# A fused hybrid encoder layer on 8 cores: peer_v gathered by a list of distinct experts made on the chip, instead of once for every token and pick

## The diff under test

GpSimd gathers all 64 chunks of peer_u first and then 64 chunks of peer_v. A chunk of peer_v no longer holds one row for each of 128 (token, pick) pairs but up to 128 distinct experts of the core; a list of experts, one slot each, is made while the dots of peer_u go on (ScalarE makes one-hot matrices, TensorE counts and looks up, VectorE ranks). Slots that hold no expert get the index 16384, which lies outside the table, and the gather leaves them out. After the last dot, a 128x64 weight matrix for each chunk is made from the gates and activations, and TensorE multiplies it with the chunk's rows. The gathers have 9 buffers in place of 15. The g2 pieces of w_ada go behind w_q, four before the list, four while it is made, and eight among the chunks of peer_v; four pieces of g1 go ahead of the first w_in pieces. The row of w_ada's product is now added to the bias by VectorE for all 128 partitions at once, with a stationary operand of 32 columns in place of 1.

```diff
+EARLY = 4
+
+
+def g1_pieces(i):
+
+    return EARLY + i * (KD - EARLY) // (KD // 2), EARLY + (i + 1) * (KD - EARLY) // (KD // 2)
...
+LOADS = (ada_loads("sc1") + ada_loads("sh1") + ada_loads("g1", 0, EARLY) + chunk_loads("q0") + key_loads() + ada_loads("sc2") + pair_loads("o0", "o1")
          + ada_loads("sh2") + pair_loads("v0", "v1") + quad_loads("hin0", "hin1", "gc0", "gc1") + pair_loads("gb0", "gb1")
-         + pair_loads("out0", "out2") + pair_loads("out1", "out3") + ada_loads("g2", 0, 8) + pair_loads("wq0", "wq2")
-         + pair_loads("wq1", "wq3") + ada_loads("g2", 8))
+         + pair_loads("out0", "out2") + pair_loads("out1", "out3") + pair_loads("wq0", "wq2") + pair_loads("wq1", "wq3")
+         + ada_loads("g2"))
 LOAD = {name: n for n, name in enumerate(LOADS)}
 SLOTS = 14
 JOINS = {0: list(range(8)), LOAD[("hin0", 0)]: [8, 9, 10, 11], LOAD[("gb0", 0)]: [12, 13]}
-LEAVES = {LOAD[("wq1", 0)]: 4}
+HOT_SLOTS, G2_SLOTS = (12, 13), (8, 9, 10)
+ONLY = {LOAD[("g2", 0)]: list(G2_SLOTS)}
...
+GROUP, LOOK = 8, 4
+BANK |= {"ids": 0, "m": 5, "base": 6, "slots": 6, "wt": 2, "g2r0": 0, "g2r1": 1, "y0": 5, "y1": 6, "fold_z2": 0}
+BANK |= {f"ht{i}": 1 + i % 4 for i in range(OWN // LOOK)}
+BANK |= {f"look{i}": i % 5 for i in range(OWN // LOOK)}
+BANK |= {f"w{i}": (3 + i) % 5 for i in range(OWN // GROUP)}
...
-LEAD = 6
-
-
-def u_lead(j):
-    return max(1, LEAD - max(0, j - PICKS // 4) // 4)
-
-
-GATHERS = []
-for _j in range(PICKS):
-    GATHERS.append(("u", _j))
-    while sum(table == "v" for table, _ in GATHERS) < _j + 1 - u_lead(_j):
-        GATHERS.append(("v", sum(table == "v" for table, _ in GATHERS)))
-GATHERS += [("v", _j) for _j in range(sum(table == "v" for table, _ in GATHERS), PICKS)]
+CHUNKS = PICKS
+BATCH = 16
+GATHERS = [("u", j) for j in range(PICKS)] + [("v", c) for c in range(CHUNKS)]
 GATHER = {name: n for n, name in enumerate(GATHERS)}
-G_SLOTS = 15
-DIAGS = 8
+G_SLOTS = 9
+AT_RANK, AT_LOOK, AT_SLOT, AT_HOT, AT_INDEX = 30, 33, 49, 51, 61
+G2_CHUNKS = {3 + 5 * i: 8 + i for i in range(8)}
...
+                if table == "u":
+                    pool.indirect_dma_start(gathered[s][:, :], None, pu_d[:, :],
+                                            bass.IndirectOffsetOnAxis(ap=expert[:, j:j + 1], axis=0)
+                                            ).then_inc(gathered_in[s], 16)
+                else:
+                    if j == 0:
+                        pool.wait_ge(index_made, 1)
+                    pool.indirect_dma_start(gathered[s][:, :], None, pv_d[:, :],
+                                            bass.IndirectOffsetOnAxis(ap=index[:, j:j + 1], axis=0),
+                                            bounds_check=last_expert, oob_is_err=False).then_inc(gathered_in[s], 16)
...
+            def one_hot(dst, minus, first, n, sem_made):
+
+                for t in range(n):
+                    order.mark(act.activation(dst[:, t, :], iota[:, :], ACT.Abs, bias=minus[:, first + t:first + t + 1]))
+                order.settle()
+                order.link(act.activation(dst[:, :, :], dst[:, :, :], ACT.Relu, scale=-1.0, bias=1.0))
+                act.sem_inc(sem_made, 1)
+
...
+            ready("ids")
+            order.link(act.activation(minus_id[:, :, :], bank("ids")[:, 0:2 * OWN].rearrange("p (s t) -> p s t", s=2), ACT.Copy,
+                                      scale=-1.0))
+            act.sem_inc(bank_free[BANK["ids"]], 1)
+            per_batch = BATCH // GROUP
+            for b in range(OWN // BATCH):
+                if b >= 2:
+                    act.wait_ge(m_added, per_batch * (b - 1))
+                one_hot(hot[b % 2], minus_id[:, 0, :], b * BATCH, BATCH, hot1_made)
+                for i in range(per_batch):
+                    if b:
+                        act.wait_ge(m_added, per_batch * (b - 1) + i + 1)
+                    one_hot(hot2[i], minus_id[:, 1, :], b * BATCH + i * GROUP, GROUP, hot2_made)
+                for i in range(BATCH // LOOK):
+                    copied(f"ht{b * BATCH // LOOK + i}", hot_t_kept, hot_t[b][:, i * LOOK:(i + 1) * LOOK, :],
+                           bank(f"ht{b * BATCH // LOOK + i}").rearrange("p (t n) -> p t n", t=LOOK))
+            act.wait_ge(counted, 1)
+            for g in range(OWN // GROUP):
+                if g >= 2:
+                    act.wait_ge(looked, (g - 1) * GROUP // LOOK)
+                one_hot(hot2[g % 2], minus_id[:, 1, :], g * GROUP, GROUP, hot2_made)
+            act.wait_ge(slot_made, 1)
+            for b in range(OWN // BATCH):
+                one_hot(hot[b], minus_p, b * BATCH, BATCH, hot_p_made)
+
+            act.wait_ge(dotted, PICKS)
+            act.activation(acts[:, :], dots[:, :], ACT.Gelu).then_inc(acted, 1)
+            for g in range(OWN // GROUP):
+                copied(f"w{g}", w_kept, w_slot[:, :, g * GROUP:(g + 1) * GROUP].rearrange("p c t -> p t c"),
+                       bank(f"w{g}").rearrange("p (t c) -> p t c", t=GROUP))
+            kept_row("g2r", row_kept["g2"], g2_row)
...
+            def ada_row(v):
+                dve.wait_ge(mods_in, 16 * 2 * NC)
+                dve.wait_ge(ada_done, ADA.index(v) + 1)
+                row = mods[:, ADA.index(v), :]
+                dve.tensor_tensor(row, ps[:, ADA_BANK, :], row, ALU.add).then_inc(row_made, 1)
...
+            def rank_experts():
+
+                ready("m")
+                order.link(dve.tensor_scalar(chosen[:, :], bank("m")[:, 0:NK], 1.0, None, ALU.min))
+                dve.sem_inc(bank_free[BANK["m"]], 1)
+                order.link(dve.tensor_tensor_scan(rank[:, :], chosen[:, :], chosen[:, :], 0.0, ALU.add, ALU.max))
+                dve.sem_inc(counted, 1)
+                ready("base")
+                order.link(dve.tensor_copy(base_rank[:, :], bank("base")[:, 0:1]))
+                dve.sem_inc(bank_free[BANK["base"]], 1)
+                order.link(dve.tensor_scalar(rank[:, :], rank[:, :], base_rank[:, 0:1], -1.0, ALU.add, ALU.add))
+                dve.sem_inc(rank_made, 1)
...
+            def look_up(g):
+
+                ready(f"look{g}")
+                per = GROUP // LOOK
+                dve.wait_ge(hot2_made, OWN // GROUP + g // per + 1)
+                for i in range(LOOK):
+                    t = g * LOOK + i
+                    order.mark(dve.scalar_tensor_tensor(junk[:, :], bank(f"look{g}")[:, i * NK:(i + 1) * NK], 1.0,
+                                                        hot2[g // per % 2][:, g % per * LOOK + i, :], ALU.mult, ALU.mult,
+                                                        accum_out=rank_t[:, t:t + 1]))
+                    order.settle()
+                dve.sem_inc(bank_free[BANK[f"look{g}"]], 1)
+                dve.sem_inc(looked, 1)
...
+            def one_of_chunks(g):
+                return (iota[:, 0:CHUNKS].unsqueeze(1).to_broadcast([P, GROUP, CHUNKS]),
+                        c_t[:, g * GROUP:(g + 1) * GROUP].unsqueeze(2).to_broadcast([P, GROUP, CHUNKS]))
+
+            def hot_experts(g):
+
+                if g >= 4:
+                    dve.wait_ge(hot_e_used, g - 3)
+                e = hot_e[g % 4]
+                order.link(dve.tensor_tensor(e[:, :, CHUNKS:], *one_of_chunks(g), ALU.is_equal))
+                order.link(dve.tensor_tensor(e[:, :, 0:CHUNKS], e[:, :, CHUNKS:],
+                                             e_t[:, g * GROUP:(g + 1) * GROUP].unsqueeze(2).to_broadcast([P, GROUP, CHUNKS]),
+                                             ALU.mult))
+                dve.sem_inc(hot_e_made, 1)
+
+            def list_experts():
+
+                ready("slots")
+                n, e, none = (index_f[:, i, :] for i in range(3))
+                order.mark(dve.tensor_scalar(n, bank("slots")[:, CHUNKS:2 * CHUNKS], 1.0, None, ALU.max))
+                order.mark(dve.tensor_scalar(none, bank("slots")[:, CHUNKS:2 * CHUNKS], 0.0, float(NE), ALU.is_equal, ALU.mult))
+                order.settle()
+                order.link(dve.reciprocal(n, n))
+                order.link(dve.scalar_tensor_tensor(e, bank("slots")[:, 0:CHUNKS], -1.0, n, ALU.mult, ALU.mult))
+                dve.sem_inc(bank_free[BANK["slots"]], 1)
+                order.link(dve.tensor_scalar(e, e, ROUND, None, ALU.add))
+                order.link(dve.tensor_scalar(e, e, -ROUND, None, ALU.add))
+                order.link(dve.tensor_tensor(e, e, none, ALU.add))
+                order.link(dve.tensor_copy(index[:, :], e))
+                dve.sem_inc(index_made, 1)
...
+            for j in range(PICKS):
+                take_dot(j)
+                if j == AT_RANK:
+                    rank_experts()
+                if 0 <= j - AT_LOOK < OWN // LOOK:
+                    look_up(j - AT_LOOK)
+                if j == AT_SLOT:
+                    place()
+                if 0 <= j - AT_HOT < OWN // GROUP:
+                    hot_experts(j - AT_HOT)
+                if j == AT_INDEX:
+                    list_experts()
+
+            dve.wait_ge(acted, 1)
```

(159 more changed lines are left out.)

168 lines of the change are left out of this document (86 added, 82 removed).

## What the kernel has to compute

```python
mod = silu(c) @ w_ada + b_ada                     # (1, 12288)
sh1, sc1, g1, sh2, sc2, g2 = split(mod, 6)        # 2048 each
u = LN(x) * (1 + sc1) + sh1
y = hybrid_mixer(u, w_in, ..., w_out)             # short conv + mLSTM, both directions
x = LN_1(ALPHA * x + g1 * y)
u = LN(x) * (1 + sc2) + sh2
# PEER: 8 heads, each picks 16 of 128*128 experts for every token
qh = (u @ wq).reshape(T, 8, 2, 128)
scores = einsum('thpd,hpnd->thpn', qh, subkeys)
top_s, top_i = top_k(scores, 16)                  # per head and side
best_s, best_c = top_k(all 16*16 sums of the two sides, 16)
expert = i1 * 128 + i2                            # (T, 8, 16)
gate = softmax(best_s)
act = gelu(einsum('pd,phkd->phk', u, peer_u[expert]))
y = einsum('phk,phkd->pd', gate * act, peer_v[expert])
x = LN_2(ALPHA * x + g2 * y)
```

## The kernel as it stood

| what | value |
|---|---|
| time, median of 3 runs | 1001.68 us (999.68 to 1001.68) |
| the profiled execution's own time | 1000.37 us |
| its span in the profile (slowest core) | 998.8 us |
| spans of the 8 cores | 993.5 to 998.8 us |
| busy: PE, PEld, DVE, ACT, POOL | 67%, 25%, 27%, 16%, 19% |
| moved by DMA | 327.10 MB, mean 327 GB/s |
| of it in the gathers' queue (q0) | 134.23 MB, 18560 packets |

### Profiler output for the unedited kernel

How to read it: one execution, slowest core, us unless ns; L and a number is a source line. 1 busy time by engine, 2 the same in 40 slices (tenths; PEclk the granted TensorE clock), 3 DMA queues, 4 the chain that set the end, 5 groups by cost and what they waited for, 6 DMA issues and landing times.

```text
span 998.8 us, 8887 instructions; the slowest of 8 cores (993.5 to 998.8 us)
## 1 busy us (share of the span) xinstructions
PE 670.3 (67%) x2904; PEld 246.5 (25%) x2904; DVE 266.4 (27%) x416; ACT 156.9 (16%) x348; POOL 187.2 (19%) x161
## 2 busy tenths in 40 slices
PE   0667678799889879988677734645555655555553
PEld 0313044356445532222223201111111111111111
DVE  4100003103041010011121685333323233333334
ACT  0620053111011110110021113111111111111110
POOL 4000000000000000000000215654454443435300
PEclk9977558579898879987869855665656667566566
DMA  8999987999999999999999999999999999999992
GB/s 265 347 335 345 335 294 250 325 350 345 327 344 336 338 345 336 338 343 341 338 342 340 332 342 345 332 339 337 338 332 344 344 332 337 337 346 329 331 346 95
DMA packets 46438, 327.10 MB, mean 327 GB/s; under 512 B 5977, under 2 KB 5977, under 8 KB 6771
## 3 DMA queue, kind: packets, MB, share of 16 engines
q1 hardware_dynamic: 26157, 189.56, 56.0%
q0 software_dynamic: 18560, 134.23, 39.5%
q10 hardware_dynamic: 1676, 2.75, 0.9%
HBM read 325.99 MB, written 0.52 MB: 327 GB/s over the span
## 4 chain that ended last, share of the span: by engine, by line
DMA 64%; PE 26%; issue 3%; DVE 2%; SPq 2%; ACT 1%; POOL 1%; ACTq 0%; DVEq 0%; POOLq 0%
DMA gathered<-peer_v,expert 32%; DMA slot<-w_ada 18%; DMA slot<-w_in 7%; PE ps L949 5%; PE ps L1018 4%; PE ps L1159 3%; DMA slot<-w_q 3%; PE ps L1238 3%; DMA slot<-w_out 3%; PE ps L1111 2%; SPq L394 2%; PE ps L997 2%; PE ps L971 1%; PE ps L1073 1%; PE ps L1100 1%
## 5 line engine op out<-in xcount | busy, mean ns | idle before, releaser
L1238 PE MATMUL ps<-gathered,diag 128*64 128x512 f32 x512 | 210.3, 969 | 161.6 <-DMA gathered<-peer_v,expert 161.6
L450 POOL DMA_INDIRECT gathered<-peer_u,expert x64 | 93.6, 1463 | 674.9 <-DVEq L871 541.2
L879 DVE SCALAR_TENSOR_TENSOR gathered<-gathered,u_twice 128x2048 f32<-128x2048 f32 x64 | 146.7, 2292 | 239.9 <-DMA gathered<-peer_u,expert 237.4
L949 PE MATMUL ps<-slot,cond 128*1 128x512 f32 x768 | 131.7, 803 | 96.0 <-DMA slot<-w_ada 96.0
L1238 PEld LDWEIGHTS ps<-gathered,diag 128*64 128x64 f32 x512 | 51.5, 197 | 320.9 <-issue 320.8
L450 POOL DMA_INDIRECT gathered<-peer_v,expert x64 | 82.6, 1291 | 76.5 <-PE ps L1238 43.6
L949 PEld LDWEIGHTS ps<-slot,cond 128*1 128x1 f32 x768 | 15.8, 85 | 183.2 <-issue 182.3
L600 ACT ACTIVATE acts<-dots 128x1 f32<-128x1 f32 x64 | 13.0, 203 | 303.6 <-DVEq L882 303.4
L1018 PE MATMUL ps<-slot,y_t 128*64 128x512 f32 x128 | 35.0, 708 | 11.5 <-DVEq L799 6.7
L1018 PE MATMUL ps<-slot,u_t 128*64 128x512 f32 x128 | 32.2, 651 | 9.0 <-DMA slot<-w_q 9.0
L997 PE MATMUL ps<-slot,u_own 128*64 128x512 f32 x128 | 32.6, 632 | 4.7 <-DMA slot<-w_in 4.7
(11 more groups left out here) (228 smaller groups left out, 449.7 us busy)
## 6 DMA issues: line engine op xcount, KB each, us to landing
slot<-w_ada SPq DMA_DIRECT2D x96, 1024.0 KB, 21.5
slot<-w_in SPq DMA_DIRECT2D x44, 1024.0 KB, 22.8
slot<-w_out SPq DMA_DIRECT2D x16, 1024.0 KB, 29.7
slot<-w_q SPq DMA_DIRECT2D x16, 1024.0 KB, 28.5
xn<-x_nat SPq DMA_DIRECT2D x4, 1024.0 KB, 13.3
slot<-w_kt SPq DMA_DIRECT2D x4, 1024.0 KB, 16.7
sk_t<-subkeys ACTq DMA_DIRECT2D x1, 1024.0 KB, 11.2
gathered<-peer_u,expert POOLq DMA_INDIRECT x64, 41.8
```

Source lines behind the costliest of these rows:

```text
L450: pool.indirect_dma_start(gathered[s][:, :], None, (pu_d if table == "u" else pv_d)[:, :], bass.IndirectOffsetOnAxis(ap=expert[:, j:j + 1] ...
L879: order.link(dve.scalar_tensor_tensor(gathered[s][:, :], gathered[s][:, :], 1.0, u2_twice[:, :], ALU.mult, ALU.mult, accum_out=dots[:, j:j ...
L949: mm = pe.matmul(ps[32 * c:32 * c + 1, ADA_BANK, :], cond[:, k:k + 1], w[:, c, :], start=k == 0, stop=k == KD - 1)
L1238: mm = pe.matmul(outs[c], diag[:, j % DIAGS, :], gathered[s][:, c * CH:(c + 1) * CH], start=j == 0, stop=j == PICKS - 1)
```

## Timing with the edit

The edit cost 2.0% of the run time.

The change makes the kernel slower: 1020.21 us (median of 9 runs, 1017.51 to 1027.36) against 1000.94 us before (10 runs), a ratio of 1.0199 with a 95% interval of 1.0177 to 1.0222. The prediction was 952 us, with 925 to 998 as its range.

What follows compares the result with a forecast made beforehand. The prediction took DMA to bound the whole span: 1001.7 - 72 (bytes saved) + 7 (idle DMA in the dots) + 5 (weight matrices) + 10 (not meshing) = 952 us, range 925 to 998 us.

Steps and rivals of the forecast that it cites:

- The bytes saved: peer_v gathers: about 5300 distinct experts for 8192 picks leave 43 MB of 67.1, saving some 24 MB or 72 us.
- VectorE and ScalarE work for the list, mostly hidden: Among the peer_u dots: list work mostly fits in VectorE's idle time; 7 us of idle DMA allowed.
- The weight matrices: Between last dot and first sum: making them takes 20 us, of which 9 buffers hide about 15; 5 us added.
- Moving w_ada's pieces: g1 and g2 pieces placed elsewhere in the kernel: costs nothing or fills a hole; no time added.
- TensorE's clock, and the sums: Sums alone at the end: TensorE busy, higher clock, 2.0 to 2.2 us a chunk, 128 to 141 us for 64.
- The prediction's way to a slower kernel: Sums at the end: clock stays at 0.60, 210 us of sums, end near 1014 us; slower given 0.13.
- Sums and gathers not meshing: Last stage: TensorE's sums and DMA's gathers take about equally long but do not mesh; 10 us added.

## Review

### Why the prediction was wrong

The main cause is that the change puts a serial path between the last stream of peer_u and the sums: the list work among the dots on VectorE, and behind the last dot the making of the weight matrices. Once the nine gather buffers are full, DMA has nothing to do meanwhile; GpSimd waited 28.65 us for the first sum before it could issue the tenth gather of peer_v. With both pieces of work left out (stand-in weights, and as stand-in rows the picks' own, three in ten left out) the kernel took 962.94 us; with both it takes 1020.21, or 1031.15 with the same stand-in rows. That is 57 us, or 68 us with the same rows (66 by the ratios to the kernel before, timed beside each), and the prediction had put 12 us on them: 7 of idle DMA in the dots and 5 for the weights. No run changed the number of buffers alone, so what the cut from 15 to 9 costs is not shown.

- **The bytes saved.** The prediction assumed about 5300 distinct experts, 24 MB and 72 us. In the slowest core the gathers' queue moved 20.07 MB less, so 47.0 MB of peer_v remain, 5742 rows of 8 KB, and the saving is about 60 us at 337 GB/s. The mechanism was right: with all rows fetched again and nothing else changed the kernel took 1073.43 us, 53 us more (49 by the ratios). The size was off by 12 us.
- **"VectorE and ScalarE work for the list, mostly hidden, since DVE is busy only 18.40 of 50 us among the gathers": this step failed, and it is the largest miss.** The 18.40 us were an average over a stage in which every chunk of peer_u (one gather of 128 rows, 3.1 us of DMA) was followed by as long a chunk of peer_v, for which VectorE had nothing to do. The change takes the peer_v chunks out of that stage. A dot, 2.67 us, then has 3.1 us and not 6.2, and with four look-ups it takes 4.63, with one batch of expert one-hots 4.4. VectorE waited 28.7 us for peer_u rows after and 237.4 us before. From 675 us on VectorE sets the pace, and the last dot ends at 824 us. With the list work left out the sums started 40 us earlier than with it on the same rows, at 815.8 instead of 856.1 us, and the kernel took 992.68 us instead of 1031.15: 38 us.
- **The weight matrices, guessed at 20 us of which the nine buffers would hide about 15: this step failed too.** From the last dot to the first sum it took 35 us, 27.54 of them 128 matmuls with a stationary operand of 128x128 each and only 64 columns to move. The nine buffers could hide only part of it: with 0.73 MB in a chunk they are full after some 20 us of DMA, and in the 40 us from 820 to 860 us DMA was busy 0.47 of the time. With the stage left out the kernel took 1000.66 us, 20 us less (23 by the ratios); with the list work gone as well, leaving it out gave 28 to 30 us (992.68 to 962.94).
- **Moving w_ada's pieces "costs nothing or fills a hole".** It did neither alone. From 100 to 200 us the DMA share rose from 0.90 to 1.00, which is 10 us by the traces (no run isolates it), and a new hole of 21 us opened between 520 and 550 us. There w_q's last load has been issued, the first picks aren't made, and w_ada's pieces have only three buffers, which are freed by w_q's last matmuls. With the first eight of these pieces sent through all buffers, and so four less in the last stage, the kernel took 1004.24 us, 16 us less. The prediction had looked at how much is moved and not at which buffers are free at that time.
- **TensorE's clock, and the sums.** The prediction's way to a slower kernel was that the clock stays at 0.60, with the last dot at 758 and the weights ready at 778 us. The clock did not stay there: the sums, alone at the end, took 122.1 us instead of 210.3, or 1.91 us a chunk where 2.0 to 2.2 were taken, at a granted clock of 0.97 from 900 to 950 us, close to the upper of its two levels, 2.4 GHz, with TensorE busy 42.72 of 50 us. The last dot came at 824 and the weights at 859 us. So the outcome came out slower, but not in that way. The Trainium skill ("TensorE: Matmul & The Clock Gate", Part 1: The HAM clock gate) says that the clock follows how busy TensorE has been lately; by the rows of this stage the trace agrees. The stretch ahead of it does not fit: from 829 to 857 us TensorE was busy 27.54 of 28 us, and the granted clock stayed at 0.50.
- **Sums and gathers not meshing, 10 us: about right in size.** From 860 to 1005 us DMA was busy 0.93 of 145 us, so it stood idle for 10 us, most of it before 900 us, while TensorE worked off the nine chunks that were waiting.
- **The late list by itself costs nothing that shows.** One would take the 30 us without an issued gather (788.60 to 819.38 us) for the loss. With gathers that don't wait for the list the sums began at 856.07 instead of 858.93 us and the kernel took 1031.15 us. As long as the weights come after the last dot, earlier gathers only wait longer in their buffers.

Together: 952 us predicted, 12 us for bytes and 54 us for the list and the weights (66 less the 12 allowed) make 1018; the 16 us that w_ada's pieces gave when eight went through all buffers, less the 10 us won between 100 and 200 us, lead to 1024, against 1020 measured. Such terms overlap, so a rest of this size says nothing.

### What to carry to other kernels

When a stage of two interleaved streams is pulled apart, the idle time of an engine in the old stage is no measure of the room in the new one: divide each engine's work per chunk by the time that a chunk now takes, with the added work in. Work that depends on the whole of the first stream (a list, a weight matrix) is hidden behind the second only as far as buffers reach, here nine chunks, and a buffer that is filled with fewer bytes hides less. One can cut the dependency, or keep loads that depend on nothing for that time, and check which buffers are free then. Skipping rows in a gather did pay its bytes in full (49 to 53 us for 20 MB), so the idea fails here on its preparation and not on the gather.

### What the runs showed of the hardware that was not expected

- Rows whose index lies beyond the bound cost no DMA time that the runs show. Of the 64 chunks 55 are gathered behind the first sum, 17.2 of the 20.07 MB left out, and with these rows fetched the time from the first sum to the last grew by some 52 us: 331 GB/s, close to the 337 at which DMA ran from 900 to 950 us.
- A TensorE that looks busy can stay at the low clock. While the weight matrices were made (829 to 857 us) matmuls were busy 27.54 and weight loads 27.38 of 28 us, with 128 loads of 128x128 and matmuls of 421 ns for 64 columns, and the granted clock was 0.50, the 1.2 GHz level. It was still 0.50 from 858 to 863 us, in the first sums, and 1.00 from 868 to 880 us.
- Where the rows of a chunk lie seems to matter. With 114.85 MB at the picks' own places, three rows in ten left out, the last stage took 149 to 158 us on the eight cores, against 142 to 146 us with 114.16 MB placed by rank. The changed kernel's `place` spreads ranks first over bits 2, 3, 4 and 6 of the partition number. The Trainium skill ("DMA: Bandwidth & Descriptors", The descriptor swizzle) gives, for one 1 MiB transfer to 128 partitions, groups of eight partitions (0 to 3 with 32 to 35, and so on) to each of the 16 DMA engines. Those are the groups that differ in just these bits, so ranks would be spread evenly over the engines; no run here isolates that.
